# A hybrid decoder block on eight cores: attention score tiles in pairs that share one exponential, and branch outputs and recurrence products in four common PSUM banks

## The diff under test

Two consecutive score tiles form a pair, which may belong to different heads or branches. TensorE writes them side by side into a PSUM tensor of two banks (1024 columns), and one activation takes the exponential of both into a PT tile of 1024 columns; a first tile that does not begin at column 0 or a second that does is placed so that the pair has no hole in it. There are two such PSUM tensors in place of three single banks, and three wide PT tiles in place of five narrow ones. The value products of a pair follow two pairs behind its scores, and the steps that depend on the compressed branch ("top", "sel") stand two tiles later in the schedule, "sq" and "rms" too.

The four other banks are common to branch outputs and recurrence products. The order is worked out while the program is built: each use takes, of the banks that no branch output holds, the one freed longest ago, and waits for the reader of that bank's use before. A branch output holds its bank from its first value product to its last. The unused remainder of the value operand is sliced off by width, and the share of attention steps between slots of the recurrence is worked out in pairs.

```diff
@@ -83,9 +83,8 @@
...
-NOB = 2
-LAG = 3
-NPT = LAG + 2
+LAG = 2
+NPT = LAG + 1
 NSLOT = 11
...
@@ -96,17 +95,18 @@
...
-    steps, late, free, of, asked = [], [], [(b, None) for b in range(NOB)], {}, []
-
-    def values(n, c, g, item):
-        key = ("out", c, 4 * g + item[0], item[1])
-        before = None
-        if item[3] == 0:
-            of[key], before = free.pop(0)
-        steps.append(("pv", n, c, g, item, of[key], before))
-        if item[3] == item[4] - 1:
-            steps.append(("out", c, g, item[0], item[1], of[key]))
-            free.append((of[key], key))
+    steps, late, pair, asked = [], [], [], []
+
+    def values(n, tiles):
+        for c, g, item, base in tiles:
+            steps.append(("pv", n, c, g, item, base, (c, g, item, base) == tiles[-1]))
+            if item[3] == item[4] - 1:
+                steps.append(("out", c, g, item[0], item[1]))
+
+    def base_of(second, item):
+        lo, hi = span(item[2])
+        assert hi == 4 or second, item
+        return 4 - lo if second else 0
...
@@ -124,30 +124,35 @@
...
                 plan.insert(at, tile)
-                ready = at + LAG + 2
+                ready = at + 2 * LAG + 3
         else:
...
         if k > 0 and k % 2 == 0:
-            asked += [(7 + 2 * tq, ("sq", k // 2 - 1, tq)) for tq in range(4)] + [(15, ("rms", k // 2 - 1))]
+            asked += [(9 + 2 * tq, ("sq", k // 2 - 1, tq)) for tq in range(4)] + [(17, ("rms", k // 2 - 1))]
             asked += [(ready + 10 + 2 * tq, ("onb", k // 2 - 1, tq)) for tq in range(4)]
...
         for m, (k_, item) in enumerate(plan):
-            steps.append(("st", n, k_ // 2, k_ % 2, item))
-            late.append((n, k_ // 2, k_ % 2, item))
-            n += 1
-            if len(late) > LAG:
-                values(*late.pop(0))
+            pair.append((k_ // 2, k_ % 2, item, base_of(len(pair), item)))
+            if len(pair) == 2:
+                steps.append(("st", n, pair))
+                late.append((n, pair))
+                n += 1
+                pair = []
+                if len(late) > LAG:
+                    values(*late.pop(0))
             follow(m)
...
         if k == -1:
+            assert not pair
             while late:
...
             steps.append(("sel", 0))
+    assert not pair
     while late:
...
@@ -243,8 +248,9 @@
...
-    ps = [es.enter_context(nc.psum_tensor(f"ps{i}", [128, 512], F32)) for i in range(8)]
-    psb = [p[:].bitcast(BF16) for p in ps]
+    ps2 = [es.enter_context(nc.psum_tensor(f"ps{i}", [128, 1024], F32)) for i in range(4)]
+    ps = [ps2[i // 2][:, i % 2 * 512:i % 2 * 512 + 512] for i in range(8)]
+    psb = [p.bitcast(BF16) for p in ps]
...
@@ -303,7 +309,7 @@
...
     al = Arena(B0)
-    PT = [al(f"PT{i}", [128, 512], BF16) for i in range(NPT)]
+    PT = [al(f"PT{i}", [128, 1024], BF16) for i in range(NPT)]
     onsa = [al(f"onsa{i}", [128, 4, 512], F32) for i in range(2)]
...
@@ -929,10 +935,8 @@
...
-    STB = [0, 1, 2]
-    OUTB = [3, 4]
-    RECB = [5, 6, 7]
-    NST, NREC = len(STB), len(RECB)
+    RECB = [4, 5, 6, 7]
+    NST = 2
     SCHED, NTILES = nsa_schedule()
...
@@ -953,27 +957,46 @@
...
             LOAD += [len(ahead) + 2 * (("D", period) in ahead), len(behind)]
-    REC_ORDER = tables.setdefault("order of the recurrence's banks", [])
-    REC_AT = {key: n for n, key in enumerate(REC_ORDER)}
+    REC_READ["pv"] = (a_dve, "out")
+    REC_ORDER = tables.setdefault("order of the shared banks", [])
+    REC_AT, REC_BEFORE = {}, {}
+
+    def share_banks():
+
+        freed, last, held = {b: b - 9 for b in RECB}, {b: None for b in RECB}, {}
+        for at, (use, i, ends) in enumerate(REC_ORDER):
+            if ends:
+                freed[held.pop(i)] = at
+                continue
+            b = min((b for b in RECB if b not in held.values()), key=lambda b: freed[b])
+            REC_AT[use, i], REC_BEFORE[use, i] = b, last[b]
+            freed[b], last[b] = at, (use, i)
+            if use == "pv":
+                held[i] = b
+
+    share_banks()
     def rec_bank(use, i):
-        return RECB[0] if learning else RECB[REC_AT[use, i] % NREC]
+        return RECB[0] if learning else REC_AT[use, i]
     def rec_take(e, s, use, i):
-
         if learning:
             if s == 0:
-                REC_ORDER.append((use, i))
+                REC_ORDER.append((use, i, False))
             return RECB[0]
-        n = REC_AT[use, i]
-        if n >= NREC:
-            before, tile = REC_ORDER[n - NREC]
+        if REC_BEFORE[use, i]:
+            before, tile = REC_BEFORE[use, i]
             who, what = REC_READ[before]
-            who.wait_ge(e, (what, s) + (tile if before == "tp" else (tile,)))
-        return RECB[n % NREC]
-
-
-    cols = [(span(step[4][2])[1] - span(step[4][2])[0]) * 128 + 120 if step[0] == "st" else 720 for step in SCHED if step[0] in ("st", "gap")]
+            who.wait_ge(e, (what, s) + (tile if before in ("tp", "pv") else (tile,)))
+        return REC_AT[use, i]
+
+    def rec_end(s, use, i):
+        if learning and s == 0:
+            REC_ORDER.append((use, i, True))
+
+
+    cols = [sum((span(tile[2][2])[1] - span(tile[2][2])[0]) * 128 + 90 for tile in step[2]) if step[0] == "st" else 720
+            for step in SCHED if step[0] in ("st", "gap")]
     room = [max(1, 5 - load) for load in LOAD[:-4]] + [0] * 4
...
@@ -1003,50 +1026,53 @@
...
-    def before_event(s, key):
-        return ("out", s) + key[1:]
-
-
     def pe_attn(e, s):
+        def scores(n, st, c, g, item, base):
+            h, br, parts, _, _ = item
+            hh = 4 * g + h
+            if br == 0:
+                mm(e, st[:, base * 128:base * 128 + 512], kcT[g][0:96, :], QK[0:96, hh, c * 512:(c + 1) * 512], True, False)
+                return mm(e, st[:, base * 128:base * 128 + 512], ident, cmpmask[:, c * 512:(c + 1) * 512], False, True)
+            if br == 1:
+                a_dve.wait_ge(e, ("sel", s, 2 * c + g))
+            for kt, dq, lo, hi, at in parts:
+                begins, ends = at == parts[0][4], at == parts[-1][4]
+                diag, edge = dq >= 0, br == 2 and dq <= -1
+                m_ = mm(e, st[:, (base + at) * 128:(base + at + hi - lo + 1) * 128], QK[0:96, 6 + 2 * br + g, kt * 128:(kt + 1) * 128],
+                        QK[0:96, hh, c * 512 + lo * 128:c * 512 + (hi + 1) * 128], begins, ends and not (diag or edge), True)
+                if diag or edge:
+                    to = base + at + (dq if diag else dq + 4) - lo
+                    m_ = mm(e, st[:, to * 128:(to + 1) * 128], ident, causal if diag else anti, False, ends, True)
+            return m_
+
         for at, step in enumerate(SCHED):
...
             if step[0] == "st":
-                _, n, c, g, (h, br, parts, _, _) = step
-                hh = 4 * g + h
-                st = ps[STB[n % NST]]
+                _, n, tiles = step
                 if n >= NST:
                     a_act.wait_ge(e, ("exp", s, n - NST))
-                if br == 0:
-                    mm(e, st[:], kcT[g][0:96, :], QK[0:96, hh, c * 512:(c + 1) * 512], True, False)
-                    m_ = mm(e, st[:], ident, cmpmask[:, c * 512:(c + 1) * 512], False, True)
-                else:
-                    if br == 1:
-                        a_dve.wait_ge(e, ("sel", s, 2 * c + g))
-                    for kt, dq, lo, hi, at in parts:
-                        begins, ends = at == parts[0][4], at == parts[-1][4]
-                        diag, edge = dq >= 0, br == 2 and dq <= -1
-                        m_ = mm(e, st[:, at * 128:(at + hi - lo + 1) * 128], QK[0:96, 6 + 2 * br + g, kt * 128:(kt + 1) * 128],
-                                QK[0:96, hh, c * 512 + lo * 128:c * 512 + (hi + 1) * 128], begins, ends and not (diag or edge), True)
-                        if diag or edge:
-                            to = at + (dq if diag else dq + 4) - lo
-                            m_ = mm(e, st[:, to * 128:(to + 1) * 128], ident, causal if diag else anti, False, ends, True)
+                for tile in tiles:
+                    m_ = scores(n, ps2[n % NST], *tile)
                 m_.then_inc(*a_pe.up(("st", s, n)))
             elif step[0] == "pv":
-                _, n, c, g, (h, br, parts, at_, of_), ob, before = step
+                _, n, c, g, (h, br, parts, at_, of_), base, last = step
                 width = 65 if br else 97
+                hh = 4 * g + h
                 a_act.wait_ge(e, ("exp", s, n))
-                if before:
-                    a_dve.wait_ge(e, before_event(s, before))
+                if at_ == 0:
+                    b = rec_take(e, s, "pv", (c, hh, br))
+                b = rec_bank("pv", (c, hh, br))
                 for kt, dq, lo, hi, at in parts:
                     for tq in range(lo, hi + 1):
-                        rhs = Vtok[:, kt, (br - 1) * 2 + g, :] if br else vca[g][:]
-                        col = (at + tq - lo) * 128
```

(19 more changed lines are left out.)

## The program it belongs to

```python
BATCH, SEQ, D_MODEL = 16, 2048, 1024
...
def nsa_compressed(q, k, v, cmp_pos, cmp_w1, cmp_w2):
    ...
    s = jnp.einsum('btghd,bngd->bghtn', q, kc, preferred_element_type=jnp.float32) * (NSA_HEAD_DIM ** -0.5)
    ...
    p = masked_softmax(s, valid) * has_any
    o = jnp.einsum('bghtn,bngd->btghd', p.astype(vc.dtype), vc)
    return o, p
...
    # nsa_selected: for each query block, the 8 best key blocks of 64; nsa_window: the last 512 keys
    p = masked_softmax(s, mask)
    return jnp.einsum('bghck,bkgd->bcghd', p.astype(vb.dtype), vb)
...
def gated_delta_rule(q, k, v, g, beta):
    ...
    tmat = lax.linalg.triangular_solve(a + eye, jnp.broadcast_to(eye, a.shape), left_side=True,
                                       lower=True, unit_diagonal=True)
    u = tmat @ (v * beta[..., None])
    w = tmat @ (kb * jnp.exp(gc)[..., None])
    ...
    def step(S, xs):
        q_i, k_i, u_i, w_i, gc_i, qk_i = xs
        v_new = u_i - w_i @ S
        o = (q_i * jnp.exp(gc_i)[..., None]) @ S + qk_i @ v_new
        g_last = gc_i[..., -1:]
        S = S * jnp.exp(g_last)[..., None] + jnp.einsum('bhck,bhcv->bhkv', k_i * jnp.exp(g_last - gc_i)[..., None], v_new)
        return S, o
...
    o_nsa = gates[..., 0:1] * o_cmp + gates[..., 1:2] * o_slc + gates[..., 2:3] * o_win
    o_nsa = rmsnorm(o_nsa.reshape(B, T, NSA_WIDTH).astype(x.dtype), nsa_norm_g)
    o_gdn = gdn_mixer(gdn_qkv, gdn_z, gdn_b, gdn_a, gdn_conv_w, gdn_a_log, gdn_dt_bias, gdn_norm_g)
    x = x + jnp.concatenate([o_nsa, o_gdn], axis=-1) @ w_out
```

## Where the time went without the edit

| | us |
|---|---|
| median of 3 runs | 2480.22 (2477.18 to 2480.6) |
| the profiled execution, its own time | 2478.55 |
| its span on the slowest core | 2477.0 |
| spans of the eight cores | 2460.7 to 2477.0 |
| TensorE matmuls busy | 2191.1 (88%) |
| ScalarE busy | 1255.5 (51%) |
| VectorE busy | 1276.7 (52%) |
| GpSimd busy | 651.8 (26%) |

### One profiled run, no edit

One profiled execution on the slowest core, in us unless ns is written; L12 is line 12 of the kernel. 1 busy time (PEld: TensorE's weight loads), 2 busy tenths in 40 slices (PEclk: granted clock), 3 DMA queues, 4 the chain that ended last, 5 costly groups with the idle time before them and its releaser, 6 DMA issues.

```text
span 2477.0 us, 57323 instructions; the slowest of 8 cores (2460.7 to 2477.0 us)
## 1 busy us (share of the span) xinstructions
PE 2191.1 (88%) x20144; PEld 1237.7 (50%) x20340; DVE 1276.7 (52%) x2625; ACT 1255.5 (51%) x2517; POOL 651.8 (26%) x1023
## 2 busy tenths in 40 slices
PE   3889678898978999999979986898888899999997
PEld 2544356666744444444445343676666444444443
DVE  3778668776646212222258786777665631122222
ACT  3778568887943111211157875788878321122111
POOL 1211136555530220011012112465555012101100
PEclk9999889999989999999989998999999899999998
DMA  6411000000046763446341110000000866534422
GB/s 125 125 18 30 6 2 12 7 9 10 7 103 218 130 116 93 107 76 109 104 140 44 26 27 1 7 7 11 7 7 11 246 139 114 97 108 92 75 58 85
DMA packets 65847, 167.80 MB, mean 68 GB/s; under 512 B 8992, under 2 KB 9120, under 8 KB 64800
## 3 DMA queue, kind: packets, MB, share of 16 engines
q0 software_dynamic: 40176, 77.85, 19.5%
q1 hardware_dynamic: 25392, 86.27, 10.7%
HBM read 208.37 MB, written 33.55 MB: 98 GB/s over the span
## 4 chain that ended last, share of the span: by engine, by line
PE 64%; DVE 14%; issue 8%; ACT 7%; DMA 3%; POOL 2%; DVEq 1%; SPq 1%; ACTq 0%; POOLq 0%
PE ps L420 62%; DVE s_gacc L434 5%; DMA s_oxt<-x 2%; ACT s_PT L423 1%; ACT s_gacc L423 1%; DMA s_cbf<-cbf 1%; DVE s_sm L426 1%; ACT s_gxbuf L423 1%; ACT s_gq L423 1%; DVE s_tmpo L426 1%; DVEq L59 1%; DMA s_n_xt<-x 1%; ACT s_gXY L423 1%; PE ps L550 1%; DVE s_selb L431 0%
## 5 line engine op out<-in xcount | busy, mean ns | idle before, releaser
L420 PE MATMUL ps<-s_hT,s_fwgu 128*128 128x512 bf16 x2760 | 609.6, 381 | 7.5 <-DVE s_hT L426 4.5
L423 ACT ACTIVATE s_PT<-ps 128x512 bf16<-128x512 f32 (+1 forms) x928 | 503.7, 590 | 123.6 <-PE ps L420 117.0
L420 PEld LDWEIGHTS ps<-s_hT,s_fwgu 128*128 128x128 bf16 x2816 | 276.3, 98 | 339.9 <-issue 10.5
L420 PE MATMUL ps<-s_QK 96*128 96x512 bf16 (+3 forms) x1088 | 345.5, 342 | 6.7 <-ACT s_PT L423 5.5
L423 ACT ACTIVATE s_fsgt<-ps 128x512 bf16<-128x512 f32 x176 | 105.2, 598 | 484.8 <-PE ps L420 484.7
L420 PE MATMUL ps<-s_Vtok,s_PT 128*128 128x65 bf16 x3296 | 246.9, 196 | 14.0 <-DVE s_onsa L426 5.4
L420 PEld LDWEIGHTS ps<-s_Vtok,s_PT 128*128 128x128 bf16 x3296 | 202.3, 100 | 97.2 <-issue 25.6
L1580 POOL DMA_DIRECT2D s_fwgu<-wg x88 | 47.2, 536 | 762.8 <-PE ps L420 758.6
L434 DVE SCALAR_TENSOR_TENSOR s_gacc<-s_gxbuf,s_convw,s_gacc 128x512 f32<-128x512 f32 x288 | 214.0, 750 | 44.5 <-ACT s_gacc L423 16.2
L426 DVE TENSOR_TENSOR s_factTb<-ps,s_fsgt 128x512 bf16<-128x512 f32 x112 | 77.5, 692 | 309.3 <-PE ps L420 309.3
L420 PE MATMUL ps<-s_hT,s_pwb 128*128 128x512 bf16 x996 | 231.7, 379 | 1.8
(11 more groups left out here) (222 smaller groups left out, 3519.5 us busy)
## 6 DMA issues: line engine op xcount, KB each, us to landing
s_fwgu<-wg POOLq DMA_DIRECT2D x88, 256.0 KB, 4.1
s_fwgu<-wu POOLq DMA_DIRECT2D x88, 256.0 KB, 4.9
s_oxt<-x SPq DMA_DIRECT2D x32, 512.0 KB, 9.6
x2s<-s_ox2t SPq DMA_DIRECT2D x32, 512.0 KB, 6.3
s_fx2t<-x2s SPq DMA_DIRECT2D x32, 512.0 KB, 4.8
out<-s_fx3t SPq DMA_DIRECT2D x32, 512.0 KB, 2.9
s_pxt<-x SPq DMA_DIRECT2D x22, 512.0 KB, 4.9
s_fwd<-wd POOLq DMA_DIRECT2D x44, 256.0 KB, 6.0
```

The costliest lines, as they stand in the source:

```text
L420: return e.matmul(out, lhsT, rhs, start=start, stop=stop, skip_group_check=skip)
L423: return e.activation(out=out, in_=in_, func=func, **kw)
```

## Expected

TensorE sets the pace (86 of 100 us busy), ScalarE close behind (82). Half to three quarters of 14 us of waits, 7 to 10 us, less 2, nets 6 to 7 per sequence, 13 for two: 2467 us, range 2440 to 2497.

## Timing with the edit

The kernel now needs 0.74% more time.

The changed kernel takes 2497.98 us (2480.41 before); the ratio is 1.0074, 95% interval 1.0051 to 1.0096: slower by 0.7%, about 17 us.

A forecast was written before the change was run, and what follows sets the result against it.

The forecast's parts named there:

- faster was forecast: Whole kernel: about 13 us less for two sequences, 2467 us expected; chance of faster 0.58, within 0.2% 0.14, slower 0.28.
- four common banks should take away most of the waits for branch outputs: TensorE's waits for branch outputs to be read, 4.6 + 4.1 us per sequence, should mostly go with four common banks.
- The price put on losing a bank: 2 us off per sequence for recurrence copies behind 1.04 us exponentials, one bank fewer and the selection two tiles later.
- The gain on ScalarE: Exponentials, 320 to 700 us: some 220 fixed costs of 177 ns go, 39 us of ScalarE's time per sequence.
- What that gain is worth in time: Little: TensorE waits for ScalarE only 3.1 us for PT and 2.3 us for the recurrence's copies.
- The selection: It comes two tiles later, its wait already 6.5 us; part of the 2 us taken off per sequence.
- The rival named in the prediction: Products and outputs block each other in four banks, pairs lengthen the recurrence's chain: about 2500 us; slower had chance 0.28.

## Looking back

### Why the prediction was wrong

**The main cause** of the 17 us is that branch outputs and recurrence products had five PSUM banks together and now have four. With single score tiles, the same order of steps and one worked-out turn for both kinds of use, four common banks took 2489.8 us and five took 2464.8: the bank is worth 25 us, 22 when branch outputs are read faster. The granted clock was 0.96 in both. The loss adds up by ratios to the kernel before: the worked-out turn over five banks gives 0.9936; one bank fewer 1.0051 (+1.15%); pairs of score tiles with two exponentials 1.0121 to 1.0140 (+0.7 to 0.9%); one exponential for the pair 1.0074 (-0.5 to -0.7%). So the pairs with their merged exponential came out at +0.23%, within the intervals, and they are what takes the fifth bank. The price of the bank was measured with single tiles and with one order of steps. Another order can cost as much by itself: with the selection two tiles earlier the changed kernel took 12.7 us more. How much of the 25 us belongs to this order was not tested.

**Direction: faster was forecast, and it is slower.** The step that failed is "four common banks should take away most of the waits for branch outputs", which was to bring most of the gain. It asked only how soon a branch output finds a bank, and there it held: value products waited 13.7 us for such reads in the kernel before and 3.4 us in the changed one. It didn't ask who gets the bank next. All waits for a branch output to be read were 13.7 us in the kernel before between 290 and 740 us (7.8 + 5.9) and 24.5 us in the changed one, and most of the waiting instructions are recurrence products, such as one that stood 1.56 us for VectorE's s_onsa; before, only value products waited for these reads.

**The price put on losing a bank was the term that was mis-sized.** The prediction took off 2 us per sequence for a copy behind a longer exponential, a bank fewer and a later selection together. The bank alone cost 13.2 us per sequence (432.5 to 445.7 us for the first mixers), and the coarser order of pairs another 0.7 to 0.9% of the time, 9 to 11 us per sequence, which had no price of its own.

**The gain on ScalarE was mis-sized as well.** Forecast were 39 us of its time per sequence, from 177 ns for each exponential saved. Measured were 28.5 us between 290 and 740 us: 256.5 us for 464 exponentials before and 228.0 us for 232 after. Of ScalarE's busy time as a whole only 17.8 us went (331.2 to 313.5 us for the first mixers). A duration in the profile isn't the spacing: two activations of 512 columns, 0.60 us each when alone, took about 1.09 us in a row, since the second begins before the first has ended, and one of 1024 took 1.02 us. The Trainium skill, "ScalarE: Activation LUTs", section "What ACT_TABLE_LOAD costs", says that activations back to back overlap by about 93 ns; this trace agrees, with about 0.11 us by these spacings.

**What that gain is worth in time came out a little above what the waits said.** The prediction read it from TensorE's waits for ScalarE, 5.4 us per sequence, of which it counted half to three quarters. Splitting the pair's exponential in two again cost 10 to 16 us for both sequences, 5 to 8 us each, for 20 us more of the exponentials' time per sequence (247.7 against 228.0 us between 290 and 740 us). The upper figure includes executions at a lower granted clock, so how far the waits fall short isn't settled. In this stage TensorE is busy 86% of the time and ScalarE 82%, so a saving on either may count for more than the waits listed for it.

**The selection: its wait rose, also where it stands no later.** It went from 12.4 to 17.9 us (290 to 740 us), but with single tiles and the selection where it was before it rose to 18.8 us (four common banks) and 21.3 us (five, the faster kernel). Putting the selection two tiles earlier in the changed kernel left the wait at 17.0 us and made the kernel slower, 2509.9 us. That TensorE simply arrives there earlier is a likely reading and was not shown.

**The rival named in the prediction was the one that came true:** outputs and products block each other in four banks, about 2500 us. Of its two parts the runs showed the banks directly, and for the pairs that they cost 0.7 to 0.9% before the merge; that this comes by recurrence copies standing behind longer exponentials was not shown.

**What fell on the way.** My first explanation was that four banks are too few because VectorE reads a branch output late, after a reciprocal and a small product that it works out first. With these steps left out, the waits for branch outputs went to 4.2 us in the changed kernel, but it stayed 18 us behind the kernel before with the same cut, and four banks stayed 22 us behind five. So the number of banks costs about the same with the slow reader and with the fast one; the slow reads make more of it visible in the list of waits. With them left out the parts add up as before: the turn over five banks took off 15 us, one bank fewer cost 22, and the pairs with their merged exponential 11, 18 in all. How the 22 us are shared out between mechanisms stays open: of 13.2 us in the first mixers, 8.8 are longer busy time of TensorE for the same matmuls, with no wait against it.

### What to carry to other kernels

Before trading a PSUM bank for a cheaper instruction, run the kernel with that bank simply unused: here this costs 1.15%, and the merged exponential gives back 0.5 to 0.7%. When two kinds of use are put into one pool, ask for each who takes the bank next and how long the reader before it takes; a pool lets a short chain wait for a long one. The turn itself was worth having: with the score tiles left single and five banks in it, the kernel took 2464.8 us in place of 2477.5.

### What was not expected of the hardware

Leaving out the reciprocal and one tiny product of VectorE (four values per partition; for the compressed branch a tiny sum as well) for each branch output took about 70 us off the kernel before, 35 us per sequence, though TensorE's waits for branch outputs were 13.7 us per sequence and VectorE was busy only 292 of 439 us. VectorE's busy time fell by 44 us per sequence. In the first mixers, which went from 439.3 to 407.0 us, TensorE had 25.8 us less idle time and 6.5 us less busy time. The granted clock rose as well, from 0.92 to 0.94 in this stretch and from 0.959 to 0.969 over the run: TensorE paused less and was at 1.2 GHz, the lower of its two levels, for less of the time. How much of the gain is the shorter chain and how much the clock was not separated. It suggests that an engine at 66% whose short instructions stand in order ahead of what others wait for can pace a stage.

TensorE's busy time for the same 6,311 matmuls of the first mixers was 365.3 us with four common banks and 356.5 us with five, with single score tiles and branch outputs read early in both, at mean durations that differ by 1 or 2 ns (195 and 194 ns for a value product, 389 and 387 ns for a score product of 512 columns). On average over the eight cores the durations of the single matmuls add up to 1376.5 and 1375.6 us, while the time in which at least one of them runs is 361.8 and 355.1 us. So less of the same work overlaps with four banks. A busy time that differs for equal work can be the trace of short stalls that no list of waits shows.
